# A top-k threshold search with its first thirteen bits on a 16-bit integer copy

**Trace summary.** How to read it: one execution, slowest core, us unless ns; L and a number is a source line. 1 busy time by engine, 2 the same in 40 slices (tenths; PEclk the granted TensorE clock), 3 DMA queues, 4 the chain that set the end, 5 groups by cost and what they waited for, 6 DMA issues and landing times.

```text
span 2877.3 us, 47332 instructions; the slowest of 8 cores (2850.0 to 2877.3 us)
## 1 busy us (share of the span) xinstructions
PE 2236.6 (78%) x14572; PEld 1371.9 (48%) x14572; DVE 1677.7 (58%) x3540; ACT 1522.4 (53%) x2699; POOL 1110.1 (39%) x976
## 2 busy tenths in 40 slices
PE   3536668989788888867869797989888887884967
PEld 2414526464554636425347464646363543632525
DVE  2164382858679597892003437393949689699000
ACT  4334335556565655535545555556565555644641
POOL 0173524444352514423224453535252352413533
PEclk9757888989798998988979898989889797996989
DMA  9887955555454635433456565656464543632446
GB/s 270 269 273 238 306 196 196 193 183 192 159 171 158 194 110 188 142 110 103 139 168 221 187 201 177 205 176 205 161 199 139 167 149 132 199 106 75 143 146 212
DMA packets 149623, 514.98 MB, mean 179 GB/s; under 512 B 15489, under 2 KB 29825, under 8 KB 146690
## 3 DMA queue, kind: packets, MB, share of 16 engines
q1 hardware_dynamic: 134674, 443.80, 47.3%
q0 software_dynamic: 13552, 56.63, 6.3%
q10 hardware_dynamic: 1152, 11.53, 1.3%
HBM read 468.91 MB, written 42.99 MB: 178 GB/s over the span
## 4 chain that ended last, share of the span: by engine, by line
PE 57%; issue 14%; ACT 12%; DMA 6%; POOL 5%; DVE 4%; SPq 2%; ACTq 0%; POOLq 0%; DVEq 0%
PE be L883 12%; PE be L896 11%; PE be L615 8%; PE al L719 4%; PE be L861 4%; PE al L735 3%; DMA arena<-w_down 3%; PE be L679 2%; PE al L716 2%; PE be L802 2%; ACT arena L1050 2%; SPq L1623 2%; PE al L772 1%; DMA E_d<-arena 1%; ACT arena L1199 1%
## 5 line engine op out<-in xcount | busy, mean ns | idle before, releaser
L1347 DVE TENSOR_SCALAR_CACHE_REDUCE arena<-arena 128x384 int8<-128x384 f32 (+6 forms) x728 | 1048.1, 1477 | 1.9 <-DVE arena L1356 1.9
L1313 DVE SCALAR_TENSOR_TENSOR arena<-al,arena 128x512 f32<-128x512 f32 (+3 forms) x320 | 213.6, 670 | 726.9 <-ACT al L1040 708.7
L883 PE MATMUL be<-arena 128*128 128x256 bf16 x4096 | 495.5, 279 | 12.3 <-ACT arena L1193 10.9
L896 PE MATMUL be<-arena 128*128 128x512 bf16 x2048 | 490.4, 387 | 5.5 <-DMA arena<-wblk 5.0
L1050 ACT ACTIVATE arena<-al 128x1024 bf16<-128x1024 f32 x272 | 277.8, 1021 | 340.1 <-PE al L719 231.1
L883 PEld LDWEIGHTS be<-arena 128*128 128x128 bf16 x4096 | 399.4, 100 | 92.0 <-issue 33.7
L1556 POOL TENSOR_TENSOR arena<-arena 128x512 bf16<-128x512 f32 x256 | 266.1, 1043 | 389.4 <-ACT arena L1193 388.7
L896 PEld LDWEIGHTS be<-arena 128*128 128x128 bf16 x2048 | 204.0, 100 | 254.6 <-issue 30.2
L615 PE MATMUL be<-arena 128*128 128x256 bf16 x2048 | 264.8, 293 | 26.0 <-ACT arena L965 12.9
L1193 ACT ACTIVATE arena<-be 128x512 f32<-128x512 f32 x256 | 152.7, 597 | 214.0 <-PE be L883 191.6
L615 PEld LDWEIGHTS be<-arena 128*128 128x128 bf16 x2048 | 215.0, 106 | 70.1 <-issue 27.4
(11 more groups left out here) (178 smaller groups left out, 3221.1 us busy)
## 6 DMA issues: line engine op xcount, KB each, us to landing
arena<-wblk SPq DMA_DIRECT2D x730, 512.0 KB, 4.6
arena<-x SPq DMA_DIRECT2D x64, 512.0 KB, 4.8
arena<-w_up POOLq DMA_DIRECT2D x16, 1024.0 KB, 11.7
out<-arena SPq DMA_DIRECT2D x32, 512.0 KB, 3.0
wblk<-arena POOLq DMA_DIRECT2D x29, 512.0 KB, 8.5
arena<-w_in ACTq DMA_DIRECT2D x8, 1408.0 KB, 17.9
arena<-w_down POOLq DMA_DIRECT2D x16, 512.0 KB, 9.8
arena<-w_down POOLq DMA_DIRECT2D x8, 1024.0 KB, 12.4
```

What stands on the lines that cost most here:

```text
L883: mm = e.matmul(out=bb(k % 2)[:, f * 256:(f + 1) * 256], lhsT=wv[:, kc, f * 128:(f + 1) * 128], rhs=hnT[:, kc, :], start=(kc == 0), stop=( ...
L896: mm = e.matmul(out=bb(2 * a + nh), lhsT=aT[:, 4 * fg + f4, a * 128:(a + 1) * 128], rhs=w[:, f4, :], start=(fg == 0 and f4 == 0), stop=(fg ...
L1313: e.scalar_tensor_tensor(out=Sc, in0=ab(2 * (n % 2) + half)[:, 0:wd], scalar=wI[p % 2][:, a, h:h + 1], in1=pert[:, c:c + wd] if h == 0 els ...
L1347: e.tensor_scalar(out=junk8[:, a, 0:n], in0=S2[:, a, 0:n], scalar1=thr[:, a:a + 1], scalar2=None, op0=ALU.is_ge, op1=ALU.add, accum_out=cn ...
```

**Starting point.**

| what | value |
|---|---|
| time, median of 3 runs | 2878.51 us (2873.81 to 3093.86) |
| profiled execution: span of its slowest core | 2877.3 us (cores 2850.0 to 2877.3) |
| TensorE matmul busy | 2236.6 us, 78% |
| VectorE busy | 1677.7 us, 58% |
| of it the counts (L1347) | 1048.1 us, 728 of them, mean 1477 ns |
| of it the two small operations of a step (L1351, L1356) | 147.3 + 169.5 us, 728 each |
| ScalarE busy | 1522.4 us, 53% |
| GpSimd busy | 1110.1 us, 39% |
| the chain that ended last | TensorE 57%, issue 14%, ScalarE 12%, DMA 6%, GpSimd 5%, VectorE 4% |
| mean granted TensorE clock | 0.876 on the slowest core |

**Computes.**

```python
dots = jnp.einsum("bthd,bsd->bths", qib.astype(jnp.float32), k_idx_f) * (IDX_DIM ** -0.5)
score = jnp.einsum("bth,bths->bts", wb.astype(jnp.float32), jax.nn.relu(dots))
causal = key_pos[None, :] <= q_pos[:, None]
score = jnp.where(causal[None], score, -jnp.inf)
_, idx = lax.top_k(score, n_sel)          # n_sel = 256, L = 2048, blocks of 128 queries
...
logits = jnp.where(valid[:, :, None, None, :], logits + bias.astype(jnp.float32), -jnp.inf)
p = jax.nn.softmax(logits, axis=-1).astype(v.dtype)
```

**Change tried.** Pairs 3 to 7 and 9 to 15 (`coarse`; all that search, but for pairs 1 and 2) split the search. Scores are first scaled by a power of two for each query, and written as int16 into R16, which lies in the bytes of tmp. Fourteen steps (`N_CRS`) count on R16 with an int16 by-product (junk16 in place of the int8 junk8). They share one threshold vector and constant step sizes for both tiles, so that a step is two counts and two small operations on both tiles. Then the threshold is turned back to float32 and 13 steps (`N_FINE`) of the old form follow, so 27 steps in place of 26. The first quarter of stage T now holds all coarse steps, the other three the fine ones. Because R16 lies in tmp, VectorE waits for o_h1 (stage O of pair p - 2) before it writes R16, and ScalarE's stage F of pair p - 2 waits until the last coarse count of pair p.

```diff
@@ -111,6 +111,8 @@
 N_PREP0, N_PREP1, N_PREP = 6, 22, 36
 N_TCUT = 4
 N_BIS = 26
+N_CRS, CRS_BITS = 14, 13
+N_FINE = N_BIS - CRS_BITS
 IDX_SCALE = float(2 ** 23) / 16
 
 
...
@@ -245,6 +247,7 @@
     wtab = sm(64).rearrange("p (a b) -> p a b", a=2)
     nhalf = sm(64).rearrange("p (a b) -> p a b", a=2)
     thr, cnt, uw, tha, thf = sm(2), sm(2), sm(2), sm(2), sm(2)
+    thc, ccnt, uc, scl = sm(2), sm(2), sm(2), sm(2)
     misc = sm(8)
 
     ring = [take(BF16, [128, 2048]) for _ in range(N_RING)]
@@ -309,6 +312,9 @@
     hn = xb
     xt1 = qT0.bitcast(F32)
     r32 = [r32_2[:, 0, :], r32_2[:, 1, :]]
+
+    R16 = flat(tmp).bitcast(I16).rearrange("p (a b) -> p a b", a=2)
+    junk16 = flat(junk8).bitcast(I16)
 
     setup_at = cur[0]
     rL = take(F32, [128, 8, 128])
@@ -373,9 +379,14 @@
     def chosen(p):
         return p % NPS > 0
 
-    TB = [0]
+    def coarse(p):
+
+        return chosen(p) and p > 2
+
+    FB, CB = [0], [0]
     for _p in range(NP):
-        TB.append(TB[-1] + (3 if chosen(_p) else 0))
+        FB.append(FB[-1] + (N_FINE if coarse(_p) else N_BIS if chosen(_p) else 0))
+        CB.append(CB[-1] + (N_CRS if coarse(_p) else 0))
 
 
 
...
@@ -1194,6 +1206,8 @@
 
         def stage_F(p, k):
             act.wait_ge(p_dn, 16 * (p + 1))
+            if p + 2 < NP:
+                act.wait_ge(v_cc, 2 * CB[p + 3])
             for a in range(2):
                 act.wait_ge(o_h1, 2 * (p + 1))
                 e.activation(out=tmp[:, a, :], in_=bb(2 * a, 2), func=AF.Square,
@@ -1337,10 +1351,48 @@
                 dve.wait_ge(v_w, 2 * (q + 1))
                 e.tensor_scalar(out=nhalf, in0=wtab, scalar1=-0.5, scalar2=None, op0=ALU.mult).then_inc(v_thp, 1)
                 dve.wait_ge(v_T, 2 * (p + 1))
-                dve.wait_ge(v_thi, q + 1)
+                dve.wait_ge(v_thi, q + 1 + CB[p] // N_CRS)
+            if coarse(p) and part == 0:
+                c = CB[p] // N_CRS
+                e.tensor_scalar(out=scl.bitcast(I32), in0=M2.bitcast(I32), scalar1=-1.0,
+                                scalar2=float((254 + CRS_BITS) << 23), op0=ALU.mult, op1=ALU.add).then_inc(v_scl, 1)
+                e.memset(thc, 0.0).then_inc(v_scl, 1)
+                dve.wait_ge(v_scl, 2 * (c + 1))
+                dve.wait_ge(o_h1, 2 * (p - 1))
+                for a in range(2):
+                    n = (i0 + a + 1) * 128
+                    e.tensor_scalar(out=R16[:, a, 0:n], in0=S2[:, a, 0:n], scalar1=scl[:, a:a + 1], scalar2=None,
+                                    op0=ALU.mult).then_inc(v_R16, 1)
+                for k in range(N_CRS):
+                    t = c * N_CRS + k
+                    h = float(2 ** (CRS_BITS - k))
+                    for a in range(2):
+                        n = (i0 + a + 1) * 128
+                        if k == 0:
+                            dve.wait_ge(v_R16, 2 * c + a + 1)
+                        else:
+                            dve.wait_ge(v_tc, t)
+                        dve.wait_ge(v_cc, 2 * t + a)
+                        e.tensor_scalar(out=junk16[:, 0:n], in0=R16[:, a, 0:n], scalar1=thc[:, a:a + 1], scalar2=None,
+                                        op0=ALU.is_ge, op1=ALU.add, accum_out=ccnt[:, a:a + 1]).then_inc(v_cc, 1)
+                    dve.wait_ge(v_cc, 2 * (t + 1))
+                    e.tensor_scalar(out=uc, in0=ccnt, scalar1=float(topk) - 0.5, scalar2=2.0 * h, op0=ALU.is_ge,
+                                    op1=ALU.mult).then_inc(v_uc, 1)
+                    dve.wait_ge(v_uc, t + 1)
+                    e.scalar_tensor_tensor(out=thc, in0=uc, scalar=-h, in1=thc, op0=ALU.add,
+                                           op1=ALU.add).then_inc(v_tc, 1)
+                dve.wait_ge(v_tc, (c + 1) * N_CRS)
+                e.scalar_tensor_tensor(out=thr, in0=thc, scalar=-0.25, in1=wtab[:, :, CRS_BITS + 1], op0=ALU.add,
+                                       op1=ALU.mult).then_inc(v_thi, 1)
             if chosen(p):
-                for k in range(N_BIS * part // N_TCUT, N_BIS * (part + 1) // N_TCUT):
-                    t = q * N_BIS + k
+                if coarse(p):
+                    k0, k1 = (0, 0) if part == 0 else (N_FINE * (part - 1) // (N_TCUT - 1), N_FINE * part // (N_TCUT - 1))
+                    kb = CRS_BITS
+                    dve.wait_ge(v_thi, q + 1 + CB[p] // N_CRS + 1)
+                else:
+                    k0, k1, kb = N_BIS * part // N_TCUT, N_BIS * (part + 1) // N_TCUT, 0
+                for kf in range(k0, k1):
+                    t, k = FB[p] + kf, kb + kf
                     for a in range(2):
                         n = (i0 + a + 1) * 128
                         dve.wait_ge(v_th, 2 * t - 1 + a)
@@ -1358,7 +1410,7 @@
             if part < N_TCUT - 1:
                 return
             if chosen(p):
-                dve.wait_ge(v_th, 2 * (q + 1) * N_BIS)
+                dve.wait_ge(v_th, 2 * FB[p + 1])
                 e.scalar_tensor_tensor(out=tha, in0=thr, scalar=-1.0, in1=thr, op0=ALU.mult,
                                        op1=ALU.max).then_inc(v_tf, 1)
                 e.tensor_tensor(out=thf, in0=thr, in1=wtab[:, :, N_BIS], op=ALU.subtract).then_inc(v_tf, 1)
```

More of the change, by code:

```diff
@@ L221, in build @@
     A_b = take(F32, [128, 8])
-    small = take(F32, [128, 464])
+    small = take(F32, [128, 472])
     sm_at = [0]
@@ L226, in sm @@
         sm_at[0] += n
-        assert sm_at[0] <= 464
+        assert sm_at[0] <= 472
         return small[:, sm_at[0] - n:sm_at[0]]
@@ L409, in build @@
         sem("v_th"), sem("v_thp"), sem("v_tf"), sem("v_negm"))
+    v_scl, v_R16, v_cc, v_uc, v_tc = sem("v_scl"), sem("v_R16"), sem("v_cc"), sem("v_uc"), sem("v_tc")
     p_qk, a_E, p_pv, a_lnS, a_rec, a_osb, o_mixA = (
```

**Estimate beforehand.** VectorE's search was taken to bound the kernel only at each sequence's last pair: 71.4 + 67.2 + some 4 = 142.6 us against 134.4, 8 us more. Both being waited for, about 15 us more gave 2893 us, range 2838 to 2908.

**Effect.** Change in run time: +1.2%.

The changed kernel takes 1.0121 times the time of the one before, 95% interval 1.0095 to 1.0147. On the 2878.51 us of before that is 2913 us, some 35 us more (27 to 42 by the interval). (The medians of all runs, 3008.61 and 2896.7 us, are not comparable, since they mix in executions with a whole die at a lower clock; the ratio leaves those out.) The mean span of the eight cores in the two profiled executions went from 2865.1 to 2897.2 us, 32 us more.

The account below looks back on a forecast made before the run.

Parts of the forecast that it names:

- The direction: Whole kernel: slower, 2893 us; chance of 0.92 for within 2%, 0.02 for slower by over 2%.
- the main mechanism: VectorE's counts: int16 as slow as float32 (2342 ns for 2048), showing only at the last pair of each sequence.
- the size of a coarse step: Last pair's search: two counts 4.40 us plus two dependent small operations 0.7 us, so 14 x 5.1 = 71.4 us.
- the preparation: Last pair's search: two conversions of about 1.3 us each and other preparation add some 4 us.
- The 27th step: Last pair's search: 14 coarse steps (71.4 us) and 13 fine (67.2 us) replace 26 steps (134.4 us).
- The other pairs hide it: Pairs other than the two last ones: their longer searches add nothing to the time.
- the new wait there costs little: ScalarE's closing stage: coarse part ends near 1254 us, just ahead of that stage's work near 1258 to 1262 us.
- The other side of the forecast: int16 counts at two elements per cycle: coarse step near 2.9 us, last search 22 us shorter, 2840 us; 30 in 100.

**Why the prediction was wrong.**

**The direction and the main mechanism held.** The forecast was 2893 us, half a per cent slower, in a range of 2838 to 2908 us; measured were 2913 us by the ratio of 1.0121. It expected that a count (the comparison of all scores of a tile with the threshold, which also sums the hits) on int16 takes as long as on float32, and it does: 2346 against 2342 ns for 2048 scores. It expected that this shows only where the attention follows the search at once, at the last pair of each sequence (pairs 7 and 15). That is the main cause of the loss: these two searches became 11.9 and 14.2 us longer (136.0 to 147.9 and 136.4 to 150.6), TensorE's waits for the mask grew from 23.6 to 49.6 us, and with the float32 search put back in these two pairs alone the kernel took 1.0024 times the time before in place of 1.0121.

**The step that failed is the size of a coarse step.** A coarse step is one of the 14 steps on the int16 copy. The forecast priced it at 5.1 us, 4.4 of it the two counts and 0.7 the two small operations, and made each last search 8 us longer. An undisturbed coarse step took 5.37 us, so 0.97 us came on top of the counts' 4.40. The two small operations last just 0.33 us of that. The rest is idle time of some 0.1 us ahead of each of the step's four operations, and the reading of the accumulator behind each count (0.08 us), which in the old form lay beside the next operation. Each operation now waits for the one before, since both tiles share one vector for the threshold and one by-product buffer. The 14 steps took 76.1 us in pair 7 and 78.4 in pair 15, in place of 71.4; the preparation took 2.7 and 3.0 us more than before, in place of 4. With the old form of the step put back, still on int16, a step took 5.04 us with four small operations, and the last searches took 143.5 and 143.9 us. That is 7.5 us over before, close to the 8 us of the forecast. So the other 4.4 and 6.7 us come from the form of the step. The 27th step was rightly seen: with one coarse step left out the last searches were 6.2 and 7.4 us shorter.

**A term was missing: VectorE's small operations and GpSimd.** The search of pair 15 grew more than that of pair 7, 14.2 against 11.9 us, with the same program. In the slowest core's trace the two small operations of the coarse step, on 128x2, last 0.17 and 0.16 us in 299 of 336 cases. In the other 37 they last 0.20 to 1.25 us, and all 37 lie over an operation of GpSimd; of the 299 only 26 do. Together they cost some 21 us of VectorE's time, by each one's excess over its usual duration: 3.0 us of it in pair 15 and 0.7 in pair 7, which is the difference between the two searches. The small operations of the old form, on 128x1, were stretched in none of the 832 cases of this trace, though 388 lay beside GpSimd's work. The Trainium skill, in "GPSIMD Engine Reference", section "Specifications", says that GpSimd shares its SBUF interfaces with VectorE, with contention when VectorE's operation runs in a two-port mode or has two SBUF inputs. The trace agrees in that the 128x2 operations are stretched only beside GpSimd's work; which of the two small operations falls under which of these cases no run here separates.

**"The other pairs hide it" and "the new wait there costs little" failed too.** The forecast compared the end of the coarse part with the start of ScalarE's closing stage for pair 7 alone, and put nothing for the others. In pairs 3, 4, 11 and 12 attention is shorter and the closing stage is ready sooner, and there it waited 0.4 to 1.8 us for the last coarse count in 28 of 32 cases (four pairs on eight cores), because the int16 copy lies in the buffer that the closing stage writes. In pairs 3 and 11 the turn, from the start of one search to the start of the next, grew by 3 us each; in 4 and 12 by 0.3 us at most. The last searches brought 26.1 us in place of the forecast's 15 or so, and these two turns 5.9 us in place of nothing. Two windows of core 5 in pair 3 show more than the wait itself, before and after (PE, PEld, DVE, ACT and POOL busy us, granted clock, DMA share, GB/s). Each starts about where the closing stage does:

```profile
574.00:584.00 10.00, 7.54 (x63) 5.08 (x61) 10.00 (x31) 6.76 (x11) 7.10 (x4) 0.83 0.05 19
584.00:594.00 10.00, 8.00 (x52) 4.12 (x49) 10.00 (x27) 1.91 (x3) 3.40 (x2) 1.00 0.84 267
```

```profile
572.00:582.00 10.00, 6.31 (x42) 4.11 (x42) 9.77 (x27) 6.78 (x11) 5.99 (x3) 0.63 0.05 18
582.00:592.00 10.00, 10.00 (x57) 5.07 (x55) 10.00 (x27) 0.00 (x0) 3.38 (x2) 0.86 0.84 280
```

TensorE was idle for 3.69 us in place of 2.46 before the copies of the closing stage let it go on. After that its granted clock was 0.63 in place of 0.83, and 0.86 in place of 1.00, a larger part at the 1.2 GHz level. It is this clock, more than the wait, that makes the 3 us. The 25 us from the start of the closing stage of pair 3 on core 0, before and after, show it without a wait, since there the closing stage did not wait in either kernel:

```profile
571.30:596.30 25.00, 15.75 (x113) 9.34 (x112) 25.00 (x71) 13.34 (x21) 12.99 (x6) 0.85 0.53 189
```

```profile
559.70:584.70 25.00, 18.00 (x113) 10.06 (x112) 24.67 (x62) 11.13 (x19) 10.87 (x6) 0.75 0.56 183
```

The turn on this core went from 147.5 to 150.5 us with no such wait, and on core 1 it took 150.6 us at a clock of 0.75 even before the change. On all eight cores of the changed kernel, and of the one with float32 in the last pairs, the turns of pairs 3 and 11 took 150.5 to 151.1 us, with the wait (27 cases) or without it (5). In the traces of all other kernels the closing stage never waited there, and 9 of 80 such turns took as long; the others took 147.2 to 148.0. So the slower course of the clock came with the wait each time (27 of 27), and by itself in 14 of 85 turns. Where it came by itself in pair 3 the closing stage started some 1.4 us later in the turn (51.5 in place of 50.1 us), so that in the changed kernel it then had no coarse count left to wait for. In pairs 4 and 12 the clock went the other way, from 0.70 to 0.77 in the same stretch of pair 4 on core 0, and the turns hardly grew despite the wait. With pairs 3, 4, 11, 12 and the last pairs put back to float32, the turns of pairs 3 and 11 were as long as before and the kernel took 1.0010 times the time before (0.9996 to 1.0025). Why a wait of about 1 us is followed by a slower clock in one pair and a faster one in another stays open.

**The other side of the forecast.** It gave 30 in 100 to a faster count and would then have had 2840 us. The premise is false for a count. The Trainium skill, in "VectorE: DVE Perf Modes", section "The perf-mode tier table (the rule you actually need)", gives a plain tensor_scalar of 2048 bf16 elements in SBUF the fourfold mode, at 693 ns. The trace agrees for a plain operation on int16: the comparison without its accumulating output took 853 ns on average, and 0.75 us where GpSimd did not work beside it. With this plain comparison in every coarse step, which leaves the counts out, a coarse step of the last pairs took 2.85 us on average, about what the forecast gave this case, and yet the kernel came to 0.9938 of the time before, about 2861 us. The waits for the mask, 23.6 us before, were gone; those for the readers of the scores, of which the forecast took a part as gone too, stayed (36.8 to 45.6 us on the eight cores, against 34.1 to 47.8 before).

**What to carry to other kernels.**

Here a narrower type sped up the plain comparison and not the one that also sums, so measure the very form of the operation before building a conversion, a buffer and a schedule around it. Merging the small operations of two independent chains into one chain can make the loop longer although it has fewer instructions (5.37 us with two small operations a step, 5.04 with four); price a loop by its period in a timeline, not by the sum of its operations. If a buffer is lent to another stage, compare the two stages' times in every turn, above all in the short ones.

**What the runs showed of the hardware that was not expected.**

- The counting operation takes 2342 to 2346 ns for 2048 elements per partition from float32 to int8, from int16 to int16 and from int16 to int8; the plain comparison from int16 to int16 takes 853 ns on average, 0.75 us without GpSimd beside it.
- Operations of 128x2 elements took up to 1.25 us in place of 0.17 beside GpSimd's work; those of 128x1 did not. With the plain int16 comparison in the coarse steps 61 of the 336 small operations were stretched, all 61 beside GpSimd's work, their mean on L1379 rose from 243 to 365 ns, and GpSimd's own 128x1024 operation of the output stage took 2444 ns in place of 2347.
- Two dependent operations of VectorE with a semaphore between them have about 0.1 us of idle time between them (18.3 us before 168 operations); with two chains side by side the idle time before all counts and small operations of 168 steps was 9.2 us, in place of 77.8.
- The same turn of pair 3 took 147.5 us at a granted clock of 0.85 behind the start of the closing stage and 150.5 us at 0.75, with no wait of ScalarE in either.
